# Two-layer trunk: input read by columns, another order in the last attention head, another start of the second layer's attention

### Which function is being tuned?

```python
def diff_attention(h, w_qkv, ...):            # layer 0, 8 heads, each a pair of 64-wide maps
    q, k, v = rms_norm(q) * 64**-0.5, rms_norm(k), v
    ...
    logits = einsum(q_blk, k) - slopes * dist          # q_blk: 128 rows, 8 blocks, keys up to the block
    p = softmax(where(allowed, logits, -inf))
    wts = p[:, :, 0] - lam * p[:, :, 1]
    return einsum(wts, v)                              # then rms_norm and @ w_o

# x: 1024 tokens x 1024, float32
h = rms_norm(x, g); x = x + diff_attention(h, ...)
x = x + sq_relu_mlp(rms_norm(x, g), w_up, w_down)      # layer 0
k_sh, v_sh = shared_kv(x, kv_norm_g, w_kv, k_g)
x = x + swa_sink_attention(rms_norm(x, g), w_q, ..., k_sh, v_sh)   # layer 1, 16 heads in 4 groups
x = x + sq_relu_mlp(rms_norm(x, g), w_up, w_down)
```

### Which lines change?

It has four parts. The first half of x is read as two halves of its columns, each with a semaphore, and TensorE's first four chunks wait for the first alone. The projections 16 to 19 alternate between the two PSUM banks as those before them do, and the first products with the values in layer 1 wait for number 18 to be copied out, since they use that bank. GpSimd makes the first group's biases ahead of the norm of k. In the last head VectorE takes both maxima of block s+1 ahead of the low part of block s-1 and the mixing of block s, and ScalarE takes the exponentials of block s+1 ahead of the high part of block s; TensorE's order there is as before. The two splits of output weights (`split_panel` 0 and 1) move to after the head's last mixing and after the last low parts.

```diff
@@ -331,6 +331,7 @@
 
         const_in, made, made2, made3 = sem("const_in"), sem("made"), sem("made2"), sem("made3")
         small_mm, sinks_done, lam_exp = sem("small_mm"), sem("sinks_done"), sem("lam_exp")
+        x_end_in = sem("x_end_in")
         x_half_in = [sem(f"x_half_in{i}") for i in range(2)]
         x_tr, x_hi_done, x_staged, x_bank_free = sem("x_tr"), sem("x_hi_done"), sem("x_staged"), sem("x_bank_free")
         x_staged_v, x_squared = sem("x_staged_v"), sem("x_squared")
@@ -520,7 +521,7 @@
 
         def proj_bank(n):
 
-            return pv if isinstance(n, int) and n < 2 * NB and n % 2 == 0 else proj
+            return pv if n < 2 * NB + 4 and n % 2 == 0 else proj
 
         def wa_rows(part, pair, even):
 
@@ -570,12 +571,13 @@
 
             col(gains[:, 0, :], io["attn_norm_g"][0].rearrange("(c p) -> p c", p=P), gain_in)
 
-            def load_x(half):
+            def load_x(half, cols, done):
                 for b in range(4):
-                    sp.dma_start(x_tok[half][:, b, :], io["x"][0, P * (4 * half + b):P * (4 * half + b + 1), :])\
-                        .then_inc(x_half_in[half], 16)
-
-            load_x(0)
+                    sp.dma_start(x_tok[half][:, b, cols], io["x"][0, P * (4 * half + b):P * (4 * half + b + 1), cols])\
+                        .then_inc(done, 16)
+
+            load_x(0, slice(0, HALF), x_half_in[0])
+            load_x(0, slice(HALF, D), x_end_in)
             small = [(gains[:, i + 1, :], src.rearrange("(c p) -> p c", p=P))
                      for i, src in enumerate((io["mlp_norm_g"][0], io["mlp_norm_g"][1],
                                               io["kv_norm_g"], io["attn_norm_g"][1]))]
@@ -598,7 +600,7 @@
 
             for i in range(4):
                 load_wa(0, i)
-            load_x(1)
+            load_x(1, slice(0, D), x_half_in[1])
 
             for n in range(0, 2 * KC, 2):
                 sp.wait_ge(x_staged, n // 2 + 1)
@@ -933,12 +935,19 @@
                 pool.tensor_tensor(v, v, rstd_q[par][:, :].unsqueeze(2).to_broadcast([P, GRP, HD]), ALU.mult)\
                     .then_inc(qb_normed, 1)
 
+            def biases(g):
+                for j in range(GRP):
+                    pool.tensor_tensor(bias_b[:, j, :], dist_b[:, :],
+                                       one(slopes, g * GRP + (NH + j)).to_broadcast([P, 256]), ALU.mult)\
+                        .then_inc(biasb_ready, 1)
+
             def group(g, lag):
 
 
                 if lag:
                     pool.wait_ge(sb_max, g * NB - (NB - 1))
                 else:
+                    biases(g)
                     pool.wait_ge(rstdb, 1)
                     pool.wait_ge(pb_free, NB)
                     norm_steps(rstd_k[:, :, :].rearrange("p a b -> p (a b)"), chain_k, NB * KVH)
@@ -947,13 +956,9 @@
                                        rstd_k[:, :, bass.ds(g, 1)].to_broadcast([P, NB, HD]), ALU.mult)\
                         .then_inc(kn_ready, 1)
                 for s in range(NB):
-                    if s == 1:
-                        if lag:
-                            pool.wait_ge(sb_max, g * NB)
-                        for j in range(GRP):
-                            pool.tensor_tensor(bias_b[:, j, :], dist_b[:, :],
-                                               one(slopes, g * GRP + (NH + j)).to_broadcast([P, 256]), ALU.mult)\
-                                .then_inc(biasb_ready, 1)
+                    if s == 1 and lag:
+                        pool.wait_ge(sb_max, g * NB)
+                        biases(g)
                     q_norm(g * NB + s, s % 4)
 
             group(0, False)
@@ -1084,8 +1089,8 @@
                 high_wT(uses, 0)
                 for s in range(NB - 1):
 
+                    last_exps(s + 1)
                     high_wT(uses, s + 1)
-                    last_exps(s + 1)
                     if s == 0:
                         act.wait_ge(red_done, NH * NB)
                         square_outputs(h * 4 - 1, 1 - par, 4)
@@ -1102,8 +1107,8 @@
                     if s in (4, 5):
                         act.drain()
                         square_outputs(h * 4 + s - 3, par, 2 * (s - 4))
-                    if s >= 5:
-                        split_panel(s - 5)
+                    if s == NB - 2:
+                        split_panel(0)
                 act.drain()
                 square_outputs(h * 4 + 3, par, 4)
                 high_early(4)
@@ -1180,6 +1185,7 @@
                 act.wait_ge(tr_ready, n + 1)
                 copy(wT_hi[:, 4 * i:4 * i + 4, :].rearrange("p a n -> p (a n)"), trb[b][:, :]).then_inc(wT_hi_done, 1)
             high_early(5)
+            split_panel(1)
             act.drain()
             square_outputs(NH * 4, 1, NB - 2)
             high_early(6)
@@ -1732,6 +1738,8 @@
 
                 both_maxima(0)
                 for s in range(NB):
+                    if s + 1 < NB:
+                        both_maxima(s + 1)
 
                     for i in range(lag_banks((s - 1) % NB)):
                         low_wT(uses["lag", s, i], i, (s - 1) % NB, wt_use(h, s, i))
@@ -1739,16 +1747,12 @@
                         row_sums(h - 1, NB - 1)
                     if s == 2:
                         o_factors(h, 1 - par)
-                    if s == NB - 1:
-                        split_panel(0)
                     mix(h, s, par, s % 2)
-                    if s + 1 < NB:
-                        both_maxima(s + 1)
                     if s % 2 == 0:
                         take_outputs(h * NB + s - 1, 1 - par if s == 0 else par, (s - 2) % NB)
                     if s == 3:
                         low_pair(uses, h, 1, par)
-                split_panel(1)
+                split_panel(0)
 
             def low_wT(use, i, block_s, wt):
                 b, _, n = use
@@ -2130,6 +2135,8 @@
                 half, c = divmod(n, KC)
                 if c == 0:
                     pe.wait_ge(x_half_in[half], 64)
+                if n == KC // 2:
+                    pe.wait_ge(x_end_in, 64)
                 if n >= 4:
                     pe.wait_ge(x_bank_free, n - 3 if n < KC else n - 1)
                 for b in range(4):
@@ -2445,7 +2452,7 @@
             def project(job, s, between=None):
                 n = job * NB + s
 
-                if not isinstance(job, int) or n >= 2 * NB:
+                if n >= 2 * NB + 4:
                     pe.wait_ge(pb_free, n)
                 elif n >= 2:
                     pe.wait_ge(pb_free, n - 1)
@@ -2534,8 +2541,8 @@
 
                 s = t % NB
                 blk, g_v = (t - 2) % NB, (t - 2) // NB
-                if t > 2:
-                    pe.wait_ge(pvb_free, t - 2)
+
+                pe.wait_ge(*((pvb_free, t - 2) if t > 2 else (pb_free, 2 * NB + 3)))
                 for b in range(2):
                     if ("p", s, b) in uses:
                         pe.wait_ge(bm_free[b], uses["p", s, b] + 1)
```

### Where does the old version spend its time?

The page is one execution under the profiler, slowest core; times in us unless marked ns, Lnnn a source line. Parts: engine busy times, 40 slices in busy tenths (PEclk is TensorE's granted clock), DMA queues, the critical chain, the costliest instruction groups (busy, mean ns, idle before and its releaser), DMA issues.

```text
span 2294.1 us, 36312 instructions
## 1 busy us (share of the span) xinstructions
PE 2206.2 (96%) x11916; PEld 1897.3 (83%) x11916; DVE 1614.6 (70%) x3218; ACT 1160.7 (51%) x2487; POOL 804.1 (35%) x1427
## 2 busy tenths in 40 slices
PE   7999999979999999999999999989999999999998
PEld 6999999968878888778877988987878888788877
DVE  6788788886666666886686388875566666876773
ACT  5566666664555555443343366664545555543342
POOL 2333333323622222332344255542632222322321
PEclk9999999989999999999998999998999999999999
DMA  6111110004234445755252100003334445763352
GB/s 195 43 29 29 28 28 22 1 19 143 96 124 152 152 152 206 262 183 170 88 184 92 38 20 20 20 10 121 109 124 152 151 152 174 265 212 126 113 178 80
DMA packets 186634, 255.95 MB, mean 112 GB/s; under 512 B 14944, under 2 KB 135776, under 8 KB 181856
## 3 DMA queue, kind: packets, MB, share of 16 engines
q1 hardware_dynamic: 186464, 253.82, 33.1%
HBM read 174.09 MB, written 79.69 MB: 111 GB/s over the span
## 4 chain that ended last, share of the span: by engine, by line
PE 79%; DVE 10%; issue 5%; ACT 2%; DMA 1%; POOLq 1%; DVEq 1%; POOL 0%; SPq 0%; ACTq 0%
PE score L2120 42%; PE trb L2120 14%; PE proj L2120 13%; PE pv L2120 6%; DVE xop L1497 2%; DVE w_op L1497 1%; PE trb L2161 1%; DVE pb L2030 1%; PE trb L2510 1%; DMA w_quad<-in_mlp_w_down 1%; ACT p L1047 1%; DVE wTb_lo L1497 1%; DMA xop<-u_dram 1%; PE trb L2215 0%; DVE p L1679 0%
## 5 line engine op out<-in xcount | busy, mean ns | idle before, releaser
L2120 PE MATMUL score<-xop,w_op 128*128 128x512 f32 x3840 | 891.5, 391 | 13.6 <-DVE xT L1812 6.9
L2120 PEld LDWEIGHTS score<-xop,w_op 128*128 128x128 f32 x3840 | 720.4, 188 | 171.2 <-issue 12.3
L2120 PE MATMUL trb<-xop,w_op 128*128 128x512 f32 x1536 | 364.7, 393 | 6.9 <-DVE quad L1812 3.6
L845 POOL TENSOR_TENSOR w_quad<-w_quad,w_sum 128x512 f32<-128x512 f32 x64 | 88.9, 1390 | 773.5 <-DVE w_op L1497 773.5
L2120 PEld LDWEIGHTS trb<-xop,w_op 128*128 128x128 f32 x1536 | 289.9, 189 | 70.5 <-DVE w_op L1497 8.5
L969 ACT ACTIVATE w_op<-w_quad 128x512 fp32r<-128x512 f32 (+1 forms) x336 | 215.5, 644 | 244.6 <-PE score L2120 117.1
L1497 DVE TENSOR_TENSOR w_op<-w_quad,w_op 128x512 fp32r<-128x512 f32 (+1 forms) x336 | 292.2, 873 | 39.7 <-ACT w_op L969 39.7
L1812 DVE TENSOR_TENSOR xT<-score,xT 128x512 f32<-128x512 f32 x160 | 110.0, 687 | 146.1 <-PE score L2120 139.6
L1497 DVE TENSOR_TENSOR xop<-xop 128x1024 fp32r<-128x1024 f32 x112 | 146.7, 1327 | 8.5 <-ACT xop L969 8.5
L969 ACT ACTIVATE quad<-score 128x512 f32<-128x512 f32 x96 | 57.3, 597 | 176.8 <-PE score L2120 174.4
L2120 PE MATMUL proj<-wa_hi,a_hi 128*128 128x384 f32 x418 | 142.7, 341 | 0.8 <-DVE v_parts L1498 0.8
(11 more groups left out here) (311 smaller groups left out, 4566.6 us busy)
## 6 DMA issues: line engine op xcount, KB each, us to landing
xop<-u_dram SPq DMA_DIRECT2D x112, 512.0 KB, 5.3
u_dram<-quad SPq DMA_DIRECT2D x32, 1536.0 KB, 10.3
w_quad<-in_mlp_w_up SPq DMA_DIRECT2D x64, 512.0 KB, 5.6
w_quad<-in_mlp_w_down SPq DMA_DIRECT2D x64, 512.0 KB, 4.9
wa_raw<-in_a_w_qkv SPq DMA_DIRECT2D x96, 128.0 KB, 2.5
quad<-xT_dram SPq DMA_DIRECT2D x32, 256.0 KB, 3.9
xT_dram<-xs SPq DMA_DIRECT2D x32, 256.0 KB, 3.1
u_dram<-quad SPq DMA_DIRECT2D x32, 256.0 KB, 4.1
```

The source lines that it names most:

```text
L845: return pool.tensor_tensor(out, x, y, ALU.subtract)
L2120: return nc.tensor.matmul(out, a, b, start=start, stop=stop, **kw)
```

### How fast was the old version?

| what | value |
|---|---|
| measured time, median of 3 (lowest, highest) | 2293.48 us (2288.99, 2294.86) |
| profiled execution: its own time, its span | 2295.84 us, 2294.1 us |
| TensorE busy | 2206.2 us, 96% |
| VectorE, ScalarE, GpSimd busy | 1614.6, 1160.7, 804.1 us |
| 480 to 490, 490 to 500 us: TensorE busy, granted clock | 7.24 us, 0.67; 8.77 us, 0.67 |
| 500 to 510, 510 to 520 us: TensorE busy, VectorE busy | 6.77, 9.56 us; 6.43, 9.29 us |
| first transposes of the blocks' weights in the last head, blocks 0, 2, 5, 6, 7 | 482.77, 490.47, 506.52, 512.09, 519.45 us |
| score products of block 7 | 508.85 to 510.52 us |
| GpSimd, four biases of the first group (L954) | 2.33 us from 1312.26 us |
| TensorE's wait for a copy of q's first rows (proj <- ACT qraw_b) | 0.7 us |

### Did it help?

The edit cost 0.54% of the run time.

The changed kernel takes 2302.77 us (median of 6, 2299.77 to 2307.33) against 2291.71 us for the kernel before (median of 6, 2287.07 to 2294.86). The ratio is 1.0054, with a 95% interval of 1.0042 to 1.0066: 0.54% slower, about 12 us. The profiled execution has a span of 2305.1 us.

A forecast was written before the change was run, and what follows sets the result against it. TensorE was taken as busy 96% of the span, so only its waits could be won. From 2293.5 us, minus 1.8 and 3.6 for the two starts, plus 6.5 for the last head, gives 2294.6 us, likely 2286 to 2302.

The forecast's parts named there:

- Start of the kernel: First transpose on TensorE: with half as many bytes of x ahead, about 2 us sooner, of which 1.8 us taken.
- Start of the second layer: TensorE's waits where layer 1 begins: second bank and earlier biases win about 4 us, of which 3.6 taken.
- the three waits that the forecast named: Second layer, TensorE: 1.1 us for the bank, 2.7 for GpSimd's norm (the larger part to go), 0.7 of the next projection.
- The last head: VectorE's maxima ahead of mixing lengthen the loop, block 6 to 8.0 us against 5.57; a loss of 6.5 us.
- 3 us given back: Last head: earlier exponentials and the moved splits of 1.2 us return about 3 of some 9 us lost.
- the range allowed for it: Opposite error in the last head: a longer loop and a clock of 0.67 over more of it, giving 2302 us.
- The early loops: Last head, early blocks: each loop 0.5 to 1 us longer, against 2.5 us for late ones.
- The rival on the other side: Last head: scores come ahead of VectorE's need, saving 3 us besides the starts' 5.4; 2285 us, no separate chance given.

### Why was the prediction wrong?

The forecast was 2294.6 us within 2286 to 2302, with 68% on no change of over 0.3%; the measured time was 2302.77 us, 0.54% slower, just outside on the slow side.

**The main cause of the outcome.** The new order in the last head costs 16 to 18 us by itself: put alone on the kernel before it gave 2309.07 against 2290.98 us, and with the old order put back in the changed kernel the time was 2286.84 in place of 2302.77 us. The rest of the change wins about 4 us. VectorE takes the maxima of block s+1 ahead of mixing block s, but TensorE issues the scores of s+1 behind the transposes of s-1, which wait for the mixing of s-1. The two engines therefore take turns: VectorE waited 15.6 us for scores (none before), TensorE 19.8 us for low parts (4.1 before), and the stretch from the transposes of block 0 to those of block 7 grew from 36.68 to 54.31 us with VectorE's work unchanged at 31 us.

**Start of the kernel: right in kind, and the size seen is nearer 1.2 us.** It was said that reading half of x's columns first would win about 1.8 us. The first transpose came at 7.56 in place of 9.82 us. The first transposes of the second half of x came at 24.77 and 24.31 us in the two traces without the new read, and at 22.76, 23.75, 23.26 and 23.66 us in the four with it: 1.2 us by the means. At the last head's first transposes of weights the four with it are at 470.97 to 473.25 us (mean 472.25), the two without it at 475.04 and 473.02 (mean 474.03). That these means differ by just the 1.8 us of the forecast is luck, as either group spreads over 2 us.

**Start of the second layer: right.** It was said that the second bank and the earlier biases would win about 3.6 us. The stretch from the end of the first MLP to layer 1's output products took 345.98 and 343.90 us in the two traces without it, and 339.75, 341.49, 341.71 and 340.64 us in the four with it: 4.0 us by the means. The traces of the kernel before and of the changed kernel alone, 345.98 and 339.75 us, would give 6.2 us, which flatters the change. Of the three waits that the forecast named, 4.5 us together, 1.3 us is left. No run had one of the two starts alone; both together, with the last head in its old order, won about 4 us (1.4 to 6.9) of the 5.4 forecast.

**The last head: right in direction and in its main mechanism, and too small by 11 us.** A loop here is the time from the first transposes of one block to those of the next. The step said that it would consist of mixing, transposes, scores, maxima, low parts and mixing, 8.0 us for block 6 against 5.57 (its terms add up to 7.7), some 9 us more over six loops, less 3 us given back: a loss of 6.5 us. The loop of block 6 measured 10.78 us, and the loss was 17.6 us from block 0 to block 7. The first six loops grew by 18.9 us and the last one shrank by 1.3 (7.36 to 6.10 us). What was mis-sized:

- *The clock was taken as unchanged; only the range allowed for it.* The sum used durations at full speed (transposes 0.87, scores 1.67 us). After, they took 1.48 and 2.5 us, and the values' matmuls of 256 columns started every 0.21 us and not every 0.12. The granted clock was 0.62 over the stretch and not 0.83. With 84 needless transposes of the identity added in TensorE's waits the clock was 0.85 and the stretch 46.09 us. So 8.2 us of the 17.6 go with the clock in that trace, and 3.7 us of the whole kernel by the medians. TensorE's two levels are 2.4 and 1.2 GHz. The Trainium skill, page "TensorE: Matmul & The Clock Gate", section "Part 1: The HAM clock gate", says that the throttled state is the default and that activity releases it. The trace with the added transposes agrees: 0.85 in place of 0.62.
- *The order costs more than 6.5 us even without the lower clock.* In the trace with the added transposes, at a clock like that before, 9.4 us of loss stay, so of the 11 us by which the forecast was too small, 8.2 go with the clock and 2.9 with the order. That 9.4 is near the 9 forecast ahead of the 3 given back is luck: the first six loops still grew by 12.5 us there, and the last one shrank by 3.0. The early loops were said to grow by 0.5 to 1 us each; from block 1 to 2 and from 2 to 3 they went from 3.87 to 6.66 and from 5.96 to 8.15 us in the changed kernel.
- *The 3 us given back did not come from where they were expected.* The exponentials that the change hides had cost VectorE 2.3 us of waits (two entries of 1.2 and 1.1 us), and no gain from hiding them shows. The split moved off the last blocks was not on the path: before, TensorE waited only 0.23 us for the mixing behind it, and with the old order and the splits moved the stretch was 37.30 us, no shorter than 36.68. What did come back is the 1.3 us of the last loop, in which VectorE no longer has any maxima to take.
- *The values were left out of the loop.* It ran from low parts through mixing (1.7 us) to the transposes. The values of the block ahead also start only when its low parts are done, and TensorE issues them before the next transposes. At the lower clock they took 2.7 us (527.18 to 529.88) and outlasted the mixing; with the added transposes, at a higher clock, they took 1.5 us and ended together with it. So the 10.78 us of block 6 are 3.9 for transposes and scores (forecast 2.5), 4.2 from there to the end of the low parts (3.5), and 2.7 for the values (1.7 for the mixing in their place).

With the low parts put ahead of the maxima again, the values run beside the maxima, and the kernel took 2293.41 us, 9.4 us less than the changed one.

The rival on the other side, that the scores come ahead of VectorE's need and the kernel takes 2285 us, is refuted by the 15.6 us.

### What carries over to other kernels?

Moving work ahead in one engine's queue brought nothing here because what feeds it did not move ahead in the other engine's queue. No run moved TensorE's scores ahead of the transposes, so what both moves together would give stays open. Before such a move, write down the loop through both queues, with every instruction that either engine issues in between. Compare what the move can win with the waits it removes: here that was 2.3 us of waiting for exponentials. When a new order makes TensorE wait every few microseconds, cost its matmuls in that stretch at the lower of its two clocks as well.

### What did the runs show of the hardware that was not expected?

Useless work on TensorE shortened a stretch: with 84 added transposes of the identity the granted clock of the last head was 0.85 in place of 0.62 and the stretch 46.09 us in place of 54.31. The median of the kernel was 3.7 us lower (2302.77 to 2299.08 us), a small gain between two sets of executions. The clock also fell where waits were short: before the change it was 0.67 from 480 to 490 us, with TensorE busy 7.24 us of 10 and no wait there longer than 2.2 us.

The time up to the last head varies between executions by about 2 us with the same code ahead of it (475.04 and 473.02 us for the same transposes), as much as the new read of x brings, so there such a gain is told from one pair of traces only with luck. It shows better early on, at about 24 us, where the traces with and without the new read do not overlap.
